# Feeding the compression weights of a two-mixer kernel through the common weight ring

**Profile.** The page is one execution under the profiler, slowest core; times in us unless marked ns, Lnnn a source line. Parts: engine busy times, 40 slices in busy tenths (PEclk is TensorE's granted clock), DMA queues, the critical chain, the costliest instruction groups (busy, mean ns, idle before and its releaser), DMA issues.

```text
span 2444.6 us, 40336 instructions
## 1 busy us (share of the span) xinstructions
PE 2400.4 (98%) x17021; PEld 2204.8 (90%) x17021; DVE 1615.7 (66%) x2448; ACT 1196.7 (49%) x1987; POOL 324.8 (13%) x362
## 2 busy tenths in 40 slices
PE   8999999999999999999999999999999999999998
PEld 7999989999999998999998768888889888889998
DVE  5687676887888877767785865643433664466753
ACT  6444666544444456665554552531333544455643
POOL 1321000322032110032441001100001000001000
PEclk9999999999999999999999999999999999999999
DMA  7667834577777775448885121233232333334552
GB/s 240 231 221 224 229 112 131 191 238 239 238 241 237 243 200 169 121 157 283 275 256 167 52 65 35 87 104 101 89 103 87 132 120 104 105 119 155 174 194 98
DMA packets 374088, 401.51 MB, mean 164 GB/s; under 512 B 44695, under 2 KB 346035, under 8 KB 373652
## 3 DMA queue, kind: packets, MB, share of 16 engines
q1 hardware_dynamic: 371160, 391.19, 50.0%
q10 hardware_dynamic: 2748, 7.76, 0.9%
HBM read 394.72 MB, written 4.19 MB: 163 GB/s over the span
## 4 chain that ended last, share of the span: by engine, by line
PE 74%; DVE 16%; ACT 4%; issue 2%; DMA 2%; POOL 1%; SPq 1%; DVEq 0%; ACTq 0%; POOLq 0%
PE bank L679 22%; PE bank L680 22%; PE bank L681 22%; DVE rounded L2452 7%; DVE plain L2437 3%; PE bank L687 3%; ACT rounded L1662 2%; PE bank L692 1%; DMA plain<-in_ffn_w_down 1%; POOL plain L3529 1%; PE bank L1103 1%; DVE plain L2584 1%; PE bank L1133 1%; DVE plain L2689 0%; DVE plain L2729 0%
## 5 line engine op out<-in xcount | busy, mean ns | idle before, releaser
L679 PE MATMUL bank<-rounded 128*128 128x256 f32 (+2 forms) x3480 | 1080.8, 311 | 9.1 <-DVE rounded L2452 4.0
L680 PE MATMUL bank<-rounded 128*128 128x256 f32 (+2 forms) x3480 | 1065.1, 306 | 0.0
L681 PE MATMUL bank<-rounded 128*128 128x256 f32 (+2 forms) x3480 | 1065.0, 306 | 0.0
L2452 DVE TENSOR_TENSOR rounded<-plain,rounded 128x1024 fp32r<-128x1024 f32 (+1 forms) x630 | 743.5, 1227 | 396.7 <-ACT rounded L1662 396.4
L1662 ACT ACTIVATE rounded<-plain 128x1024 fp32r<-128x1024 f32 (+1 forms) x630 | 616.4, 1032 | 373.8 <-PE bank L681 283.1
L679 PEld LDWEIGHTS bank<-rounded 128*128 128x128 f32 x3480 | 665.0, 191 | 59.3 <-issue 9.5
L681 PEld LDWEIGHTS bank<-rounded 128*128 128x128 f32 x3480 | 665.2, 191 | 29.0
L680 PEld LDWEIGHTS bank<-rounded 128*128 128x128 f32 x3480 | 665.6, 191 | 27.9
L679 PE MATMUL bank<-rounded,rounded 128*128 128x256 f32 (+2 forms) x1472 | 449.3, 305 | 11.3 <-DVE rounded L2452 5.0
L680 PE MATMUL bank<-rounded,rounded 128*128 128x256 f32 (+2 forms) x1472 | 446.0, 303 | 0.0
L681 PE MATMUL bank<-rounded,rounded 128*128 128x256 f32 (+2 forms) x1472 | 445.9, 303 | 0.0
(11 more groups left out here) (311 smaller groups left out, 1919.1 us busy)
## 6 DMA issues: line engine op xcount, KB each, us to landing
plain<-in_mlp_w SPq DMA_DIRECT2D x64, 1024.0 KB, 5.2
plain<-in_ada_w SPq DMA_DIRECT2D x48, 1024.0 KB, 5.6
plain<-in_ffn_w_gate SPq DMA_DIRECT2D x44, 1024.0 KB, 5.3
plain<-in_ffn_w_up SPq DMA_DIRECT2D x44, 1024.0 KB, 6.0
plain<-in_ffn_w_down SPq DMA_DIRECT2D x32, 1024.0 KB, 5.2
plain<-in_w_in SPq DMA_DIRECT2D x32, 1024.0 KB, 5.2
plain<-in_od_w_in SPq DMA_DIRECT2D x32, 1024.0 KB, 5.3
plain<-in_ffn_w_down SPq DMA_DIRECT2D x16, 768.0 KB, 5.1
```

The costliest lines, as they stand in the source:

```text
L679: pe.matmul(dst, a[0], b[0], start=first and i == 0, stop=False)
L680: pe.matmul(dst, a[0], b[1], start=False, stop=False)
L681: ins = pe.matmul(dst, a[1], b[0], start=False, stop=last and i == n - 1)
L2452: dve.tensor_tensor(low, raw, top, SUB).then_inc(*done(("lo", m, half)))
```

**Starting point.**

| quantity | value |
|---|---|
| time, median of 3 runs | 2448.09 us (2447.42 to 2451.66) |
| the profiled execution's own time | 2447.42 us |
| its span in the profile | 2444.6 us |
| TensorE busy | 2400.4 us (98%) |
| VectorE busy | 1615.7 us (66%) |
| ScalarE busy | 1196.7 us (49%) |
| GpSimd busy | 324.8 us (13%) |
| chain that ended last | PE 74%, DVE 16%, ACT 4%, issue 2%, DMA 2% |
| mean DMA rate | 164 GB/s |

**Computes.**

```python
def compress(t, w1, w2):          # t: k_cmp or v_cmp, (B, S, G, Dh)
    blocks = t[:, cmp_idx] + cmp_pos[:, None, :]          # 15 windows of 32 tokens
    blocks = blocks.transpose(0, 3, 1, 2, 4).reshape(B, G, n_cmp, CMP_LEN * Dh)   # 2048 wide
    return jax.nn.silu(blocks @ w1) @ w2                  # w1: 2048 x 256, w2: 256 x 64

kc = rms_norm(compress(k_cmp, cmp_k_w1, cmp_k_w2), k_norm)
vc = compress(v_cmp, cmp_v_w1, cmp_v_w2)
s_c = einsum('bgrqd,bgnd->bgrqn', qb, kc) * scale + bias  # scores on the compressed keys
o_c = einsum('bgrqn,bgnd->bgrqd', masked_softmax(s_c), vc)
# o = g0 * o_c + g1 * o_selected + g2 * o_window; beside it a stick-breaking and a
# sliding-window attention; the three results are gated with sigmoid(h @ w_gates) and merged
```

**Modification.** The four halves of `w1` become units of kind "raw" in the ring: the first before `wq`, the second behind it, the third between the two halves of `va`, the fourth behind `bg` 0. `compress` takes them from the raw buffer and marks the unit as used. Splits are called by "the unit three places on", so calls for the places behind the new units are added, and which unit is split at a given place shifts: on ScalarE `hi` of `bg` 2 is now the one behind the product of gate 1, on VectorE `lo` of `bg` 2 stands before `hidden(1)`. The 12 loads of bias tables go out one per unit over 12 units (before: two per unit over 6). Apart from that, the four transposes of the compressed probabilities (`compressed(1)`) move from step 2 of the attention loop, behind `second(2)` and `scores(3)`, to the end of step 1, behind `third(1)`, on TensorE; and on ScalarE the copies of their results move likewise.

```diff
@@ lay_mixer
-        b.w1 = self.X[:, :, 256:512]
@@ plan_mixer
+        def w1(kv, half):
+            self.square((s, "w1", kv, half), t[f"nsa_cmp_{'kv'[kv]}_w1"][l], half * 8, 8, 0, 256, kind="raw")
+
...
         self.gather((s, "nk"), 8, (w[:, 768:896], 128), (w[:, 1024:1152], 128))
+        w1(0, 0)
         self.paired((s, "wq"), w, 2072, 2, 0, 2)
+        w1(0, 1)
         self.square((s, "wk"), w, 0, 8, 2328, 128)
         values(0)
+        w1(1, 0)
         values(1)
         for blk in range(12):
+            if blk == 1:
+                w1(1, 1)
             self.square((s, "bg", blk), w, 0, 8, 2584 + blk * 256, 256)
@@ tensor_program: compress
+            m = U[s, "w1", kv, half]
+            uv = M.raw(m).rearrange("p (k n) -> p k n", k=8)
             if half == 0:
                 bank(s, "cb", kv)
             b = M.bank(s, "cb", kv)
-            for x in new(at(s, "w1", kv, half), at(s, "nc", kv, "B")):
+            ready(m)
+            for x in new(at(s, "nc", kv, "B")):
                 pe.wait_ge(*x)
             for i in range(8):
                 p = slice(32 * (i % 4), 32 * (i % 4) + 32)
-                ins = pe.matmul(b[p, 0:256], b_.B[kv][:, half * 8 + i, :], b_.w1[:, i, :], start=half == 0 and i < 4,
+                ins = pe.matmul(b[p, 0:256], b_.B[kv][:, half * 8 + i, :], uv[:, i, :], start=half == 0 and i < 4,
                                 stop=half == 1 and i >= 4)
-            ins.then_inc(*done((s, "cb", kv, half)))
+            ins.then_inc(*done((s, "cb", kv, half), ("unit", m)))
@@ tensor_program: loop of the attention
             if i + 1 < n:
                 scores(i + 1)
-            if i == 2:
-                compressed(1)
             gate(4 + 2 * i)
             third(i)
             if i == 0:
                 compressed(0)
+            if i == 1:
+                compressed(1)
             gate(5 + 2 * i)
@@ scalar_program: mixer
         stick(3)
+        hi(U[s, "w1", 0, 0] + 3)
         headsq(("q", 2), M.bank(s, "q", 2)[:, :], 512, ("q", 2))
         hi(U[s, "wq"] + 3)
         stick(4)
+        hi(U[s, "w1", 0, 1] + 3)
         headsq("wk", M.bank(s, "wk")[:, 0:256], 256, ("wk",))
...
         hidden(0)
+        hi(U[s, "w1", 1, 0] + 3)
...
+        hi(U[s, "w1", 1, 1] + 3)
         headroot("kc", 15)
         gate(3)
         for i in range(n):
             second(s, a_, i, 2 * (b_.jobs[i][2] + 1))
-            if i == 2:
-                compressed(1)
...
+            if i == 1:
+                compressed(1)
             gate(5 + 2 * i)
@@ vector_program: mixer
         stick(3)
+        lo(U[s, "w1", 0, 0] + 3)
...
         hidden(0)
+        lo(U[s, "w1", 0, 1] + 3)
...
         here(s, "rq")
+        lo(U[s, "w1", 1, 0] + 3)
         lo(U[s, "va", 1] + 3)
+        lo(U[s, "bg", 0] + 3)
         hidden(1)
         keyscale("nk", b_.nk, 512)
...
         first(0)
         then(0)
-        lo(U[s, "bg", 0] + 3)
+        lo(U[s, "w1", 1, 1] + 3)
@@ sync_program: behind load(m)
-            if 0 <= h < 6:
-                for x in new(*[at("end", f"a{l}", e) for e in ("pe", "act", "dve", "pool")], at("flat", 2 * h), at("flat", 2 * h + 1)):
+            if 0 <= h < 12:
+                for x in new(*[at("end", f"a{l}", e) for e in ("pe", "act", "dve", "pool")], at("flat", h)):
                     sp.wait_ge(*x)
...
-                for x in (2 * h, 2 * h + 1):
...
-            if m in (U[s, "nq", 0], U[s, "bg", 0], U[s, "bg", 1], U[s, "bg", 3]):
-                kv, half = divmod((U[s, "nq", 0], U[s, "bg", 0], U[s, "bg", 1], U[s, "bg", 3]).index(m), 2)
-                for x in new(at(s, "cb", *divmod(2 * kv + half - 1, 2)) if kv + half else None):
-                    sp.wait_ge(*x)
-                sp.dma_start(M.mix.w1, t[f"nsa_cmp_{'kv'[kv]}_w1"][l][half * 1024:half * 1024 + 1024, :].rearrange(
-                    "(k p) n -> p k n", p=128)).then_inc(*M.land("w1").done((s, "w1", kv, half)))
```

More of the change, by code:

```diff
@@ L3678, in sync_program @@
                                      t[name][l].rearrange("(k p) n -> p k n", p=128)).then_inc(*M.land("compress").done((s, "w2")))
-                for x in (2 * h, 2 * h + 1):
[L3680 to L3683, removed]
-            if m in (U[s, "nq", 0], U[s, "bg", 0], U[s, "bg", 1], U[s, "bg", 3]):
-                kv, half = divmod((U[s, "nq", 0], U[s, "bg", 0], U[s, "bg", 1], U[s, "bg", 3]).index(m), 2)
-                for x in new(at(s, "cb", *divmod(2 * kv + half - 1, 2)) if kv + half else None):
-                    sp.wait_ge(*x)
-                sp.dma_start(M.mix.w1, t[f"nsa_cmp_{'kv'[kv]}_w1"][l][half * 1024:half * 1024 + 1024, :].rearrange(
-                    "(k p) n -> p k n", p=128)).then_inc(*M.land("w1").done((s, "w1", kv, half)))
+                n = 384 if h < 8 else 256
+                dst = M.mix.Tn[:, h, :] if h < 8 else M.mix.Tw[:, h - 8, :]
+                sp.dma_start(dst, bass.AP(M.flat, h * 128 * 512 + 127, [[511, 128], [1, n]])).then_inc(
+                    *M.land("bias").done((s, "T")))
         if m == U["b1", "g", 0] + 4:
```

**Effect.** The kernel now needs 1.1% more time.

The changed kernel takes 2474.68 us (2474.43 to 2484.86), the kernel before, measured beside it, 2449.39 us: a ratio of 1.0106, 95% interval 1.0091 to 1.0122, or 25.3 us more. The forecast was 2457 us, between 2450 and 2463 us.

What follows compares the result with a forecast made beforehand. The prediction took TensorE to set the pace in both mixers, with its own work unchanged. Two added waits gave 2 x (2.5 + 2.5) = 10 us, less perhaps 1 us: 2457 us, 8 times in 10 between 2450 and 2463 us.

Steps and rivals of the forecast that it cites:

- The removed waits of SyncE were off the path: Both mixers: TensorE sets the pace, so removing SyncE's waits for the products with `w1` returns at most about 3.2 us.
- The `lo` of `bg` 2 before keyscale costs 2.1 us: VectorE: this `lo` now precedes `hidden(1)` and keyscale, so keyscale starts 2.1 us later and the scores move as much.
- Only one split comes later: Before the scores: only the split of `bg` 2 was counted as delaying TensorE; no other moved split was given a cost.
- Late loads cost about 1 us in each mixer: `bg` 1 and `bg` 2 load behind `w1` halves, so `hi` may start about 1 us later; 2.5 us taken in all.
- The transposes cost 2.5 us of waiting: Transposes behind `third(1)`, ending at 337.5; gated probabilities finish only at 340.05, so TensorE waits 2.5 us.
- TensorE stays at the full clock: Both mixers: full clock throughout was read from the rows before; the sum held waits only, nothing for a lower clock.
- About 1 us comes back at the mixers' entry: Mixers' entry: lighter DMA there may give back 1 us.

**Why the prediction was wrong.**

The prediction said slower, by two waits of TensorE, one before the scores of the first attention job and one before the moved transposes, 2.5 us each in each of the two mixers: 10 us, less 1 us that it hoped to gain, 2457 us in all. The kernel took 2474.7 us, 25.3 us more than before. Both waits are there, and both come from where it said. What failed is the sum: the lower clock behind the waits (8.6 us) and the early splits that now come in VectorE's chain (2.4 us) stood in it at nothing, and the late loads at too little (about 7 us, where the sum held 0.4 us in each mixer: 2.5 us less 2.1 us for the split).

The main cause of the loss is TensorE idling in the two mixers because work of VectorE on which it depends now ends later, and the lower clock behind each of these waits. Added up over the trace, the two mixers are 13.0 + 14.6 = 27.6 us longer up to the output of the third attention job; the whole execution lost a little less, 25.3 us. Of the 27.6 us, 2.4 had come by the first product with `w1`, 3.9 more by the third, 7.4 by the scores of the first job, 5.4 between these and the next scores, 0.3 by the third scores, and 8.3 at the transposes. The prediction had 5 us at the scores and 5 us at the transposes. Point by point:

- **The removed waits of SyncE were off the path.** Right: TensorE idled only 3.2 us in 320 us of the mixers before. But they were not removed: SyncE's waits for the products with `w1` grew from 22.4 to 38.1 us in the first mixer, since a half of `w1` keeps its raw buffer until TensorE has used it.
- **The `lo` of `bg` 2 before keyscale costs 2.1 us.** This `lo` is VectorE's part of splitting a weight, keyscale its step on the keys that the scores wait for. Right as a mechanism and in size, though the place of this `lo` is not new: the kernel before also calls it ahead of `hidden(1)`, and what moved is its `hi` on ScalarE, now one place later. With the same order of calls but the halves of `w1` in buffers of their own, the delay grew by 2.12 and 2.13 us between the third product with `w1` and the scores.
- **Only one split comes later.** The prediction put the other moved splits at nothing; this step failed. "Three places ahead" now counts the `w1` units, which are not split, so fewer splits are ahead, and a split that VectorE did in its idle time can come to stand in its chain: the split of `wq` ended before the projection of `nk` was ready and now follows it. TensorE is 1.3 and 1.1 us late at the first product with `w1`, and is so too with `w1` in buffers of its own. No run moved this split alone; that it is the cause is read from the traces.
- **Late loads cost about 1 us in each mixer.** This step failed. The loads behind a `w1` half wait for TensorE: `va` 1 kept ScalarE waiting 5.47 us for its load, TensorE is 1.9 and 2.1 us later by the third product with `w1`, and `bg` 1 came so late that the delay up to the scores grew by 3.3 and 4.0 us instead of 2.1. With `w1` in buffers of its own 19.9 of the 27.6 us are left, so the late loads are worth 7.7 us in the trace, some 1 us of it through the clock; by the times it is 4 to 5 us, with intervals that overlap.
- **The transposes cost 2.5 us of waiting.** Right: 2.55 us. Moved alone in the kernel before, they cost 6.3 us in both mixers together by the times, 4.3 + 4.0 us in the trace; the rest beyond the waits goes with the clock, 0.83 in the 10 us around them.
- **TensorE stays at the full clock.** The prediction read 1.00 in the rows before and took every wait at its bare length. This step failed. After the wait for keyscale the granted clock averaged 0.74 over 10 us of the first mixer, between the levels 1.2 and 2.4 GHz, and the way to the next scores took 2.35 us longer (3.04 us in the second mixer); after the other wait it averaged 0.88, and the 16 transposes took 3.35 instead of 1.92 us. Taken together that is 5.4 us behind the scores and 3.2 us beyond the two waits at the transposes, 8.6 us, a third of the loss. With TensorE given needless products during these waits, the clock stayed at 1.00 at both places in the first mixer, and the 2.35 us behind the scores fell to 0.01 us (3.04 to 0.01 us in the second mixer).
- **About 1 us comes back at the mixers' entry.** No run shows it: in the changed kernel TensorE's steps start within 0.05 us of those before for the first 40 us of both mixers, and then they are late.

On the clock, the Trainium skill, "TensorE: Matmul & The Clock Gate", section "What's actually happening", says that "the default state is throttled, and activity releases the throttle". By that rule a wait can have a second price, paid after it; the trace agrees, with 2.55 us of idle time followed by a stretch at 0.83 where the transposes were moved alone.

The rival explanation, that the ring alone did it and the order of the calls mattered little, falls: with `w1` in buffers of its own and every load in time 20 us of 25 stayed. That the order alone did it does not hold by the trace either, since the same order with these buffers lost 7.7 us less. With the `lo` of `bg` 2 and the transposes both put back to their later places the kernel still took 2463.0 us, 14.8 us more than the kernel before. Part of that rest is the experiment's own, since putting one split back left two of them in a row on VectorE, and TensorE waited 2.9 us for it later. How the rest divides between the late loads and the places of the other splits was not measured further.

**What to carry to other kernels.**

Before a load joins a ring with lookahead, ask which work will no longer be ahead: an entry that is not split and is freed late takes a place from those that are, and their work moves from the idle time of an engine into its chain. Where TensorE runs at 98%, count more for a wait than its length, because the clock can fall behind it: in the changed kernel 4.07 us of waiting were followed by 2.35 us lost to the lower clock and 2.55 us by 1.5 us, about one and a half times the wait in all; with `w1` in buffers of its own 2.85 us in the second mixer were followed by 3.0 us. When a step is moved earlier on one engine, compare its new start with the end of its inputs on the others: the 2.55 us of the transposes could be read from two rows of the trace before.

**What the runs showed of the hardware.**

The lower clock does not follow from the length of a wait alone. At the third product with `w1` the changed kernel waited 1.37 us in the first mixer and 1.51 us in the second and stayed at 1.00 both times, while the kernel with the `lo` of `bg` 2 and the transposes put back waited 1.45 us at the same place and showed 0.83 from 300 to 310 us. What decides between the two was not found. Stretches of lower clock also come and go outside the mixers (0.91 over the first 40 us in the trace before, 0.91 from 200 to 240 us in the trace after). The time of one kernel mostly goes with its mean granted clock: the kernel before took 2444.9 us at 0.997 and 2456.0 us at 0.991. Not all of the scatter is explained by it: with the transposes put back, one run took 2462.8 us and another 2469.7 us, both at 0.992.
